# Two expert weight loads moved ahead of the output projection, and rows and outputs of a 64-token block in one transfer each, in a two-layer diffusion backbone with mixture of experts

### Which function is being tuned?

```python
def moe_ffn(h, lw):
    ...
    grp_score = lax.top_k(sel.reshape(-1, N_GROUPS, EXPERTS_PER_GROUP), TOP_K)[0].sum(-1)
    best = jnp.argmax(grp_score, axis=-1)
    ...
    _, idx = lax.top_k(jnp.where(in_group, sel, -jnp.inf), TOP_K)
    ...
    act = jax.nn.silu(jnp.einsum('nd,edf->nef', xt, lw['w_gate'])) * jnp.einsum('nd,edf->nef', xt, lw['w_up'])
    y = jnp.einsum('nef,efd->nd', act * gates[..., None].astype(act.dtype), lw['w_down'])
    return y.reshape(b, t, d)
```

### What does the change do?

The merged branches, the gate tile and the temporary of wo move from ring slots 4 and 5 into another region (gen). The loads into slots 4 and 5 come first in the list of first expert loads and wait for o_T, the transposes of the recurrence's output, which lie ahead of the gh and wo groups. The zero fill of the row scratch (fourteen transfers of 512 KB and one of 256 KB) is issued with the load of ff instead of with that of the second half of wo, in layer 0 only. Each pair of 128 KB transfers of a block becomes one of 256 KB, and the semaphore counts are halved to match. After x_put SyncE issues the extra block's rows, the rows of expert 2, then gate and up of expert 3 (each behind its own wait), then the rows of experts 3 and 4, then down of expert 2; before it issued all four blocks of rows, then down of expert 2, then gate and up of expert 3. TensorE's filler products at the start of layer 1 go from 26 to 21.

```diff
--- before.py
+++ after.py
@@ -130,7 +130,7 @@
 UNIT_SLOT = [unit_slots(L)[0] for L in range(DEPTH)]
 SLOT_LOADS = [[UNIT_SLOT[L].count(s) for s in range(9)] for L in range(DEPTH)]
 EXPERT_LOADS = [6] * 3 + [5] * 6
-FIRST_EXPERTS = [sorted(range(MIX_SLOTS), key=lambda s: unit_slots(L)[1][s]) + [4, 5] for L in range(DEPTH)]
+FIRST_EXPERTS = [[4, 5] + sorted(range(MIX_SLOTS), key=lambda s: unit_slots(L)[1][s]) for L in range(DEPTH)]
 
 
 def held_before(L, n):
@@ -273,9 +273,9 @@
         St_out = kg[0][:, 0:1024].rearrange("p (d h v) -> p d h v", d=2, h=HH)
         St2 = kg[1][:, 0:1024].rearrange("p (d h v) -> p d h v", d=2, h=HH)
         mergedT = hrow[:, :, :].rearrange("p t c -> p (t c)").rearrange("p (j t) -> p j t", j=KC)
-        mergedS = S[:, 0:KC * TOK].rearrange("p (j t) -> p j t", j=KC)
-        gs = E[0][:, 0:768].rearrange("p (b t) -> p b t", b=2)
-        wo_tmp = W[0][:, 0:1024].rearrange("p (b c) -> p b c", b=2)
+        mergedS = gen[:, 4608:4608 + KC * TOK].rearrange("p (j t) -> p j t", j=KC)
+        gs = gen[:, 2560:3328].rearrange("p (b t) -> p b t", b=2)
+        wo_tmp = gen[:, 3328:4352].rearrange("p (b c) -> p b c", b=2)
 
 
         weights = [ring[:, s, :] for s in range(6)] + [MB, hT_gen[:, 0:4096], rows_nw[:, :]]
@@ -479,6 +479,12 @@
 
             return len([i for i in ROW_MODS if i < m and i % 2 == parity])
 
+        def halves(x):
+            return x
+
+        def slot_rows(scr, row):
+            return scr[bass.ds(row, BLK), :].rearrange("s (h c) -> h s c", h=2)
+
         def bc(ap, shape, axis):
             return ap.unsqueeze(axis).broadcast_to(shape)
 
@@ -554,20 +560,19 @@
                         for i, r in enumerate(range(NE * BLK, YROWS, P)):
                             sp.dma_start(y_scr[r:r + P, :].rearrange("p (a c) -> p a c", a=4),
                                          bc(zeros, [P, 4, 256], 1)).then_inc((*e_ydma[0:2], v_dma)[i % 3], 16)
-
-                    if (L, name) == (0, ("wo", 1)):
                         for r in range(0, XROWS - BLK, P):
                             sp.dma_start(x_scr[r:r + P, :].rearrange("p (a c) -> p a c", a=4),
                                          bc(zeros, [P, 4, 256], 1)).then_inc(x_zero, 16)
                         sp.dma_start(x_scr[XROWS - BLK:XROWS, :].rearrange("p (a c) -> p a c", a=4),
                                      bc(zeros[0:BLK, :], [BLK, 4, 256], 1)).then_inc(x_zero, 16)
 
+
                 for slot in FIRST_EXPERTS[L]:
                     if slot < MIX_SLOTS:
                         last = max(n for n in range(NU[L]) if UNIT_SLOT[L][n] == slot)
                         sp.wait_ge(group, gno(L, last_group(MIX_UNITS[L][last])) + 1)
                     elif slot == MIX_SLOTS:
-                        sp.wait_ge(x_mid, 2 * NT * (L + 1))
+                        sp.wait_ge(o_T, NT * (L + 1))
                         if L == 0:
                             for s in (*e_ydma[0:2], v_dma):
                                 sp.wait_ge(s, Y0)
@@ -583,10 +588,19 @@
                 if L > 0:
                     sp.wait_ge(y_all, L)
                     sp.wait_ge(e_xTp, NLOAD * L)
-                for row, dst, s in ((NE, xrow_o, xo_first), *((e, xrow[e % 3], x_got[e % 3]) for e in (2, 3, 4))):
-                    for hf in range(2):
-                        sp.dma_start(dst[BLK * hf:BLK * (hf + 1), :],
-                                     x_scr[row * BLK:(row + 1) * BLK, 512 * hf:512 * (hf + 1)]).then_inc(s, 16)
+                sp.dma_start(halves(xrow_o), slot_rows(x_scr, NE * BLK)).then_inc(xo_first, 16)
+
+                def first_rows(e):
+                    sp.dma_start(halves(xrow[e % 3]), slot_rows(x_scr, e * BLK)).then_inc(x_got[e % 3], 16)
+
+                first_rows(2)
+                sp.wait_ge(e_gate, L * NE + 1)
+                further_done(0, gate_and_up=True)
+                expert(L, 3, 0, 0)
+                sp.wait_ge(e_up, L * NE + 1)
+                expert(L, 3, 0, 1)
+                first_rows(3)
+                first_rows(4)
                 expert(L, 2, 6, 2)
 
                 def behind(p, c):
@@ -601,7 +615,9 @@
                     sp.wait_ge(v_pe, sp.snap(ov) * 4 + V0)
                     expert(L, e, s0, 2)
 
-                behind(0, 0)
+                sp.wait_ge(e_down, L * NE + 1)
+                sp.wait_ge(v_pe, sp.snap(ov) * 4 + V0)
+                expert(L, 3, 0, 2)
                 with sp.Fori(0, 4) as p:
                     for c in range(1, 4):
                         behind(p, c)
@@ -1024,18 +1040,14 @@
                     act.wait_ge(e_act, n + 1)
                     act.activation(gsil, bank[2][:, 0:256], ACT.Silu).then_inc(e_silu, 1)
                     act.wait_ge(e_down, n + 1)
-                    act.wait_ge(e_ydma[b], p * 32 + ((c // 3 + L * YS[b]) * 32 + YB[b]))
+                    act.wait_ge(e_ydma[b], p * 16 + ((c // 3 + L * YS[b]) * 16 + YB[b]))
                     act.copy(ysb[b], bank[1]).then_inc(e_y, 1)
                     act.wait_ge(e_y, n + 2)
-                    for hf in range(2):
-                        act.dma_start(y_scr[bass.ds(p * (3 * BLK) + c * BLK, BLK), 512 * hf:512 * (hf + 1)],
-                                      ysb[b][BLK * hf:BLK * (hf + 1), :]).then_inc(e_ydma[b], 16)
+                    act.dma_start(slot_rows(y_scr, p * (3 * BLK) + c * BLK), halves(ysb[b])).then_inc(e_ydma[b], 16)
                     if load:
                         act.wait_ge(e_xTp, p * 3 + (NLOAD * L + c))
-                        for hf in range(2):
-                            act.dma_start(xrow[(b + 1) % 3][BLK * hf:BLK * (hf + 1), :],
-                                          x_scr[bass.ds(p * (3 * BLK) + (c + 4) * BLK, BLK),
-                                                512 * hf:512 * (hf + 1)]).then_inc(x_got[(b + 1) % 3], 16)
+                        act.dma_start(halves(xrow[(b + 1) % 3]),
+                                      slot_rows(x_scr, p * (3 * BLK) + (c + 4) * BLK)).then_inc(x_got[(b + 1) % 3], 16)
                     more = act.value_load(nov[0:1, bass.ds(p * 3 + c, 1)], min_val=0, max_val=5)
                     with act.If(more > 0):
                         with act.Fori(0, more):
@@ -1043,13 +1055,9 @@
                             act.wait_ge(v_pe, b * 4 + 5)
                             act.activation(gsil, bank[6][:, 0:256], ACT.Silu).then_inc(v_act, 1)
                             row = act.snap(further_l, min_val=0, max_val=MAX_EXTRA - 1) * BLK + NE * BLK
-                            for hf in range(2):
-                                act.dma_start(xrow_o[BLK * hf:BLK * (hf + 1), :],
-                                              x_scr[bass.ds(row + BLK, BLK), 512 * hf:512 * (hf + 1)]).then_inc(xo_got, 16)
+                            act.dma_start(halves(xrow_o), slot_rows(x_scr, row + BLK)).then_inc(xo_got, 16)
                             act.wait_ge(v_dve, b * 4 + 5)
-                            for hf in range(2):
-                                act.dma_start(y_scr[bass.ds(row, BLK), 512 * hf:512 * (hf + 1)],
-                                              y_o[BLK * hf:BLK * (hf + 1), :]).then_inc(v_dma, 16)
+                            act.dma_start(slot_rows(y_scr, row), halves(y_o)).then_inc(v_dma, 16)
                             act.reg_add(further, further, 1)
                             act.reg_add(further_l, further_l, 1)
 
@@ -1060,9 +1068,9 @@
                 for c in range(1, 4):
                     expert_of(4, c, False)
                 for j in range(3):
-                    act.wait_ge(e_ydma[j], 32 * YS[j] * (L + 1) + YB[j])
-                act.wait_ge(v_dma, act.snap(further) * 32 + Y0)
-                act.wait_ge(xo_got, act.snap(further) * 32 + 1)
+                    act.wait_ge(e_ydma[j], 16 * YS[j] * (L + 1) + YB[j])
+                act.wait_ge(v_dma, act.snap(further) * 16 + Y0)
+                act.wait_ge(xo_got, act.snap(further) * 16 + 1)
                 act.sem_inc(y_all, 1)
                 for t in range(2 if L + 1 < DEPTH else NT):
                     scale_y(L, t)
@@ -1556,7 +1564,7 @@
                             dve.wait_ge(v_pe, b * 4 + 6)
                             dve.tensor_copy(aT_dst(aT_o), aT_src(6)).then_inc(v_dve, 1)
                             dve.wait_ge(v_pe, b * 4 + 7)
-                            dve.wait_ge(v_dma, b * 32 + Y0)
+                            dve.wait_ge(v_dma, b * 16 + Y0)
                             dve.tensor_copy(y_o, bank[7]).then_inc(v_dve, 1)
                             dve.reg_add(further, further, 1)
 
@@ -1771,7 +1779,7 @@
             for L in range(DEPTH):
                 if L > 0:
                     pe.wait_ge(e_y, NE * L + 1)
-                    idle_products(26, 2)
+                    idle_products(21, 2)
                 else:
                     for m in range(MOD_FIRST):
                         if m < MOD_FIRST - 1:
@@ -1936,7 +1944,7 @@
                     pe.wait_ge(e_act, n + 1)
```

(6 more changed lines are left out.)

### What did one profiled run look like?

How to read it: one execution, slowest core, us unless ns; L and a number is a source line. 1 busy time by engine, 2 the same in 40 slices (tenths; PEclk the granted TensorE clock), 3 DMA queues, 4 the chain that set the end, 5 groups by cost and what they waited for, 6 DMA issues and landing times.

```text
span 1463.6 us, 17681 instructions
## 1 busy us (share of the span) xinstructions
PE 1313.4 (90%) x6849; PEld 742.3 (51%) x6850; DVE 488.0 (33%) x887; ACT 319.1 (22%) x489; POOL 256.5 (18%) x229
## 2 busy tenths in 40 slices
PE   6999999999999977789999999998999988997672
PEld 2655455675546443345446554556654554553341
DVE  2425428762244111011144352586313521110003
ACT  2136426521001000000031662454100110000001
POOL 2720018630002000000037000673200010000001
PEclk9999999999999999999999999999999999999997
DMA  9882436543929899999873221576412689999994
GB/s 345 256 295 77 174 116 234 201 168 135 320 93 381 335 390 397 393 401 391 349 259 120 99 77 58 174 244 223 158 58 116 255 341 371 404 392 389 400 412 178
DMA packets 116798, 372.49 MB, mean 254 GB/s; under 512 B 18288, under 2 KB 33040, under 8 KB 100352
## 3 DMA queue, kind: packets, MB, share of 16 engines
q1 hardware_dynamic: 84816, 327.33, 59.0%
q0 software_dynamic: 7056, 24.05, 4.5%
q10 hardware_dynamic: 24864, 20.26, 4.4%
HBM read 341.93 MB, written 29.69 MB: 254 GB/s over the span
## 4 chain that ended last, share of the span: by engine, by line
PE 69%; DMA 19%; DVE 7%; ACT 2%; issue 2%; SPq 1%; ACTq 0%; DVEq 0%; POOL 0%; POOLq 0%
PE pG L1649 23%; PE pG L1641 10%; DMA ring<-in_w_exp_down_dram 9%; PE pS L1738 8%; PE pG L1891 6%; PE pG L1754 5%; DMA ring<-in_w_exp_gate_dram 3%; DMA ring<-in_w_exp_up_dram 3%; PE pX L1579 2%; PE pX L1738 2%; DMA ring<-in_w_in_dram 2%; PE pG L1612 2%; DVE ring L1240 2%; PE pS L1663 2%; PE pX L1704 1%
## 5 line engine op out<-in xcount | busy, mean ns | idle before, releaser
L1649 PE MATMUL pG<-hT_gen,ring 128*128 128x384 f32 x1024 | 339.6, 489 | 1.6 <-ACT hT_gen L1001 1.6
L1649 PEld LDWEIGHTS pG<-hT_gen,ring 128*128 128x128 f32 x1024 | 191.8, 190 | 141.5 <-issue 13.7
L1738 PE MATMUL pS<-ring,hT_gen 128*64 128x256 f32 x1408 | 160.0, 383 | 25.5 <-DMA ring<-in_w_exp_up_dram 15.5
L1641 PE MATMUL pG<-ring,hT_gen 128*128 128x512 f32 (+1 forms) x384 | 148.7, 543 | 2.0 <-DVE hT_gen L1174 1.6
L1738 PEld LDWEIGHTS pS<-ring,hT_gen 128*64 128x64 f32 x1408 | 101.6, 138 | 89.7 <-DMA ring<-in_w_exp_up_dram 20.1
L1539 DVE TENSOR_TENSOR hT_gen<-pS,hT_gen 128x256 f32<-128x256 f32 x32 | 19.2, 601 | 372.6 <-PE pS L1738 372.6
L1641 PEld LDWEIGHTS pG<-ring,hT_gen 128*128 128x128 f32 x384 | 71.5, 190 | 70.3 <-issue 64.0
L755 POOL DMA_INDIRECT hT_gen<-y_scr,idx x12 | 11.4, 946 | 517.0 <-ACTq L1066 513.9
L1754 PE MATMUL pG<-ring,hT_gen 128*64 128x512 f32 x352 | 83.7, 618 | 17.8 <-issue 9.0
L1891 PE MATMUL pG<-ring 128*128 128x512 f32 x192 | 83.3, 593 | 2.5 <-DVE ring L1423 2.5
L1028 ACT COPY hT_gen<-pG 128x512 f32<-128x512 f32 x32 | 18.8, 586 | 304.3 <-PE pG L1754 304.3
(11 more groups left out here) (282 smaller groups left out, 1645.1 us busy)
## 6 DMA issues: line engine op xcount, KB each, us to landing
ring<-in_w_mod_dram SPq DMA_DIRECT2D x24, 2048.0 KB, 8.4
ring<-in_w_exp_up_dram SPq DMA_DIRECT2D x22, 2048.0 KB, 33.3
ring<-in_w_exp_down_dram SPq DMA_DIRECT2D x22, 2048.0 KB, 34.2
ring<-in_w_exp_gate_dram SPq DMA_DIRECT2D x22, 2048.0 KB, 27.2
ring<-in_w_in_dram SPq DMA_DIRECT2D x20, 2048.0 KB, 8.3
modb<-in_w_exp_gate_dram SPq DMA_DIRECT2D x10, 2048.0 KB, 33.7
hT_gen<-in_w_exp_up_dram SPq DMA_DIRECT2D x10, 2048.0 KB, 36.7
rows_nw<-in_w_exp_down_dram SPq DMA_DIRECT2D x10, 2048.0 KB, 37.8
```

Source lines behind the costliest of these rows:

```text
L1641: ins = pe.matmul(ps[:, 0:width], hT[:, k, t * P:(t + 1) * P], w[:, k, 0:width], start=(k == 0), stop=(k == KC - 1))
L1649: ins = pe.matmul(ps[:, 0:TOK], w[:, k, c0:c0 + P], src[:, k, :], start=(k == 0), stop=(k == nk - 1))
L1738: ins = pe.matmul(dst[64 * hf:64 * hf + 64, 0:256], x[:, k, :], w[:, k, 256 * hf:256 * (hf + 1)], start=(k == 0), stop=(k == KC - 1))
```

### How long did it take before?

| quantity | value |
|---|---|
| median of 3 runs | 1465.08 us (1464.26 to 1466.39) |
| profiled execution: time | 1465.57 us |
| profiled execution: span | 1463.6 us |
| TensorE busy | 1313.4 us (90% of the span) |
| TensorE granted clock, mean | 0.983 of full speed |
| HBM traffic | 342 MB read, 30 MB written |
| HBM rate, 40 slices of 36.6 us | 345 256 295 77 174 116 234 201 168 135 320 93 381 335 390 397 393 401 391 349 259 120 99 77 58 174 244 223 158 58 116 255 341 371 404 392 389 400 412 178 GB/s |

### Did it help?

The kernel now needs 21.3% more time.

The changed kernel takes 1777.78 us (median of 4 runs, 1775.6 to 1780.2) against 1465.74 us before: a ratio of 1.2132, with a 95% interval of 1.2115 to 1.215. It is 312 us slower; the forecast was 10.5 us faster.

What follows compares the result with a forecast made beforehand. The expert stages were taken to set the end, with DMA engines full at 395 GB/s from 520 to 720 us. Layer 0 -6, layer 1 -1.5, filler -2 and stores -1 sum to -10.5 us: 1454.5 us, between 1448 and 1461.

Steps and rivals of the forecast that it cites:

- one store instead of two at each layer's end: -1 us together: At the end of each layer, one store replaces two: 1 us saved over both layers together.
- the head start and the wait for the scattered rows: Layer 0: expert 1's loads move into the empty 410 to 420 us; wait ends near 479 us, expert 3's gate 7 us earlier.
- layer 0, -6 us: Layer 0: expert 3's gate 7 us earlier, less about 1 us for rows 3 and 4 sharing the full stream.
- the filler products: Start of layer 1: five fewer of TensorE's 26 filler products, worth up to 4.3 us, counted as 2 us saved.
- Layer 1: Layer 1's expert stages: same head start, but two early extra blocks keep TensorE on its buffers, so only -1.5 us.
- zero fill delaying the mixer's weights (1472 us): Rival: 7.25 MB of zero fill (18 us) delays the mixer's weights by most of its length: about 1472 us; slower, chance 0.05.

### Why was the prediction wrong?

**The main cause.** The single transfers of rows and outputs were written with the column half as the slowest dimension of the DRAM pattern, which is 2, and ran on 2 of the 16 DMA engines. Put into the kernel before by themselves they took it from 1466 to 1785.93 us (one run); with the pairs put back alone, the changed kernel went from 1777.78 to 1460.55 us. The kernel before with its pairs of the old size, but with the 64 rows of each taken as even rows and then odd rows, so that the slowest dimension is 2 again, took 1810.47 us (one run). The packet counts fell by 14 for each such transfer in that run, and by exactly what two closing packets instead of 16 give in the changed kernel (24,864 to 22,944 on ScalarE's queue). The time itself shows it too: exactly two packets were under way for 315.4 us of the changed kernel and for 8.5 us of the kernel before. The loss is of the size that two engines give: 72 transfers of 256 KB are 18.9 MB, 9.4 MB on each of the two instead of 1.2 MB; at the share of one engine in 395 GB/s, 24.7 GB/s, the difference of 8.3 MB is about 335 us (an estimate; 312 us were measured).

**How it reached the end of the kernel.** In the expert stages of before, the engines were full. Now two of them carried all of the row and output blocks, the mean share from 520 to 700 us fell to 0.73, and issuing became slow: one store and one load held ScalarE for 48.1 us instead of 2.4 us. The next expert's silu stood behind them (391.8 us idle before the silu, over the span), and TensorE behind the silu (281 us). The granted clock fell with TensorE's busy time (79 of the 180 us from 520 to 700 us at 0.70, 146 us at 0.96 before) and made some products longer: sixteen of a down matrix took 5.85 us after such a gap, 3.65 us otherwise. TensorE's busy time rose by 30 us in all, so that this is the smaller part.

**Step that failed: "one store instead of two at each layer's end: -1 us together".** The prediction counted a merged transfer as the same work with one issue less, and priced it only at the ends of the layers and in SyncE's issues. The term was about +320 us in place of -1. The diff had what was needed: `"s (h c) -> h s c"` puts h, of size 2, outermost. No row that the prediction read is of a transfer of that form, and it had no rival on the form of a transfer. The Trainium skill, "DMA: Bandwidth & Descriptors", section "Rules for kernel authors", advises one 128-partition transfer in place of two halves, and in another row to keep a dimension that is a multiple of 16 outermost. The change kept the first and broke the second. With both kept for the row loads (one transfer whose slowest dimension is 128) and the outputs in pairs, the changed kernel took 1438.11 us.

**Right: the head start and the wait for the scattered rows.** With expert 1's two loads out of the way, SyncE was expected to get past its wait for the rows that GpSimd scatters at about 479 us and to issue expert 3's gate at about 480.5 us. In the changed kernel:

```profile
477.77 0.66 SPq L591 DMA_DIRECT2D hT_gen<-x_scr  x1
...
480.76 1.77 SPq L532 DMA_DIRECT2D ring<-in_w_exp_gate_dram  x1
...
483.38 17.72 SPq L594 DMA_DIRECT2D hT_gen<-x_scr  x2
```

The first two lines come close to what was expected. The third line is where it ended: the rows of experts 3 and 4 held the queue for 17.7 us, and expert 2's down load stood behind them. What was not right is the place of the head start. The prediction put the two loads into the empty stretch at 410 to 420 us; they were issued at 365.04 and 365.51 us, where the zero fill had stood, and that stretch still moved nothing.

**Right in kind, too large: layer 0, -6 us.** With the pairs put back, the weights of layer 0 end 2.4 us earlier, shown by the last down product, in the kernel before and then in that run:

```profile
723.43 3.68 PE pG L1754 x16
```
```profile
721.05 3.67 PE pG L1761 x16
```

The head start is real, but the engines stand still longer in it, as the prediction said, and new: TensorE then waits 5.2 us for expert 2's down, which now stands behind expert 3's gate and up, and gives its buffers back later. The last part of that load landed at 507.46 us, where it had landed at 496.57 us before. Window (length, busy PE PEld DVE ACT POOL, granted clock, DMA share, GB/s) and timeline of that run:

```profile
462.00:470.00 8.00, 7.06 (x58) 6.06 (x58) 3.81 (x20) 2.07 (x3) 2.06 (x2) 1.00 0.16 62
```
```profile
507.56 6.11 PE L1761 MATMUL pG<-rows_nw,hT_gen 128*64 128x512 f32 x16 [5.24 <-issue]
```

In the same 8 us the kernel before had a DMA share of 1.02, where it is 0.16 here. How much of the lost 3.6 us each of the two cost was not separated.

**Right in kind, a little small: the filler products.** Five fewer were counted at 2 us, since the normalised rows come soon after; 3.1 us were measured. With the pairs put back the time from the end of layer 0's last copy to layer 1's first projection was 22.1 us (725.33 to 747.42) instead of 25.2 us (727.72 to 752.87). The products had left the chain; it runs through the gather and the norm:

```profile
730.57 5.22 DMA hT_gen<-y_scr,idx
...
745.68 1.37 DVE hT_gen L1181 x4
747.42 5.39 PE pG L1648 x12
```

**Layer 1 gave nothing.** -1.5 us was forecast and little could be had, the prediction said, because TensorE's extra blocks set when buffers come free. With the pairs put back the start of layer 1 was 5.45 us earlier, and the end of the span 5.3 us. The reason was not tested by itself.

**The rival that was named, zero fill delaying the mixer's weights (1472 us), did not happen.** The kernel with the pairs put back has the zero fill in its new place and is 5.5 us faster than before; the second half of wo, which stood just ahead of the old place, was issued at 365.05 us, against 365.29 us before. (The 7.25 MB of that rival are units of 1,048,576 bytes; in the units of the rate beside it they are 7.6 MB, 19 us.) The range of 1448 to 1461 us held only what the rows of before could price; a new form of transfer has no row there, and deserved a rival of its own.

### What carries over to other kernels?

When two transfers become one, look at the slowest dimension of both patterns, not at the bytes: 2 outermost put a transfer on two engines and cost 320 us here; the row loads as one dimension of 128 took 22 us less than as pairs. A mean DMA share below 1 beside a queue that needs tens of us to issue, long stretches with just two packets under way, and fewer small packets than 16 for each transfer, were the marks of it. A queue that is held in this way holds its engine's own instructions too, so a store's form can become a matmul's wait.

### What did the runs show that was not expected?

Row loads in pairs that fill 64 partitions each slowed the stream of weights beside them: with 128 partitions in each load, in one transfer or in two, the rate from 520 to 700 us was 425 or 422 GB/s instead of 395, with the engines equally full (share 1.01), and the kernel before gained 22 us from that alone (1443.32 us against 1465.51). In that stretch of the kernel before, 46% of the weights' packets of 16 KB took more than 650 ns (mean 671 ns); with 128 partitions in each load, one at most of some 2,800 did, in each of three runs (means of 614 to 616 ns). The row loads themselves are 36 blocks of 256 KB, 9.4 MB, beside 96 weight loads of 2 MB, 201 MB. Why was not settled: partitions and the order on the DRAM side changed together.
